# Softmax weights normalised inside their transposing: a diagonal matrix in a decoder's attention phase

## The chip, the cores and the metric

The kernel runs on one core of one Trainium2 chip, as one launch. The metric is the time of one execution on the device in microseconds (us), the median over runs. Engines are named TensorE (PE in the rows; PEld its weight loads), VectorE (DVE), ScalarE (ACT), GpSimd (POOL) and SyncE (SP).

## The reference

A decoder trunk with two layers on 1024 tokens and 16 learned meta tokens, model width 1024, in float32. Layer 0 is a diagonal state-space mixer with a gated output, layer 1 sliding-window attention; each is followed by a mixture of experts (32 experts, two for each token). The change concerns the attention alone. Cut to what matters:

```python
# 16 query heads of 64, 4 key/value heads, window 128, blocks of 128, 16 meta tokens
s_band = einsum('bnqkgd,bnskd->bnkgqs', qb, k_band) * scale     # own and previous block
s_meta = einsum('bnqkgd,bmkd->bnkgqm', qb, k_meta) * scale
s_band = where(band_ok, s_band, NEG)                             # causal, under 128 back
probs  = softmax(concatenate([sink, s_meta, s_band], -1), -1)    # one sink logit for each head
o = einsum(probs_meta, v_meta) + einsum(probs_band, v_band)
return o @ w_o + b_o
```

## The kernel before

Phases follow each other: state-space mixer, gated output, mixture of experts, projection of queries, keys and values, attention (`phase_attend`), mixture of experts. Each phase ends in a barrier of all engines, so that none starts before the last instruction of the one before.

`phase_attend` runs `NS` = 64 steps. Step `s` handles query tile `i = s // 8` (128 tokens) and pair of heads `c = s % 8`; the two heads of a pair are `r` = 0 and 1. Queries and keys lie with the 64 dimensions of head 0 on partitions 0 to 63 and those of head 1 on 64 to 127. Query tile 0 has no previous block: its steps have 144 keys (16 meta, 128 own), all others 272.

Every engine has its own written-out order, and semaphores tie them:

- TensorE, for each step `s`: `scores(s+1)` (queries times keys into `ps_s`, double buffered by step), `outputs(s-1)` (the weighted sums of the values into `ps_o`, one buffer), `transpose_weights(s)` (the weights `pr` transposed through the identity into `ps_t`). For `i >= 1` half a projection with `w_o` (24 matmuls of 512 columns) follows in steps with `c` of 3 and 6.
- VectorE: `o_lo_part(s-2)`, `scores(s+1)` (mask added, L1891, then the negated maximum, L1895), `normalize(s)` (reciprocal of the sums, L1899; both heads' weights scaled in place, L1903), and in the first eight steps the rest of a tile of `w_o` (L1929).
- ScalarE: `o_hi_part(s-2)` (L1865), `exps(s)` (two exponentials with their sums, L1848), `copy_weights(s-1)` (`ps_t` into `pt`, L1857 and L1858), and in the first eight steps a cast of `w_o`.
- GpSimd builds the identity and two masks, then writes the sink logit of each step.

In `scores` and `outputs` the matmuls of the two heads alternate. The results of head 1 in `outputs` go to partitions 64 to 127 of `ps_o`. `outputs(s-1)` waits for `pt_done`, the copy of the transposed weights; `transpose_weights(s)` for `norm_done`.

Of the kernel before, what the change touches and what calls it, by code (L numbers as in the profile page):

```python
# [12 lines left out]
ALU = mybir.AluOpType  # L13
# [6 lines left out]
N_META = 16  # L20
# [1732 lines left out]
def phase_attend(nc, t):  # L1753
# [10 lines left out]
    with ExitStack() as ctx:  # L1764
        def sb(name, shape, dt=F32):
            return ctx.enter_context(nc.sbuf_tensor("att_" + name, shape, dt))

        def ps(name, shape):
# [3 lines left out]

        ident = sb("ident", [P, P])
        mask = sb("mask", [P, SC_W])
        mask0 = sb("mask0", [P, N_META + P])
        sinks = sb("sinks", [P, N_HEADS])
        b_o = sb("b_o", [P, D])
        raw = sb("raw", [P, 2, D])
# [3 lines left out]
        pr = sb("pr", [P, 2, H2, 1 + SC_W])  # L1782
        rs = sb("rs", [P, 2, H2])
        rinv = sb("rinv", [P, 2, H2])
        pt = sb("pt", [P, 2, H2, 3 * P])
        o_hi, o_lo = (sb(f"o_{x}", [P, 2, DC, P], F32R) for x in ("hi", "lo"))
        ps_s = ps("ps_s", [P, 4, 512])
# [5 lines left out]
        small_in, bo_in, ident_step, mask_step, sink_set, bo_added, w_hi_done, w_lo_done = (  # L1793
            sem(x) for x in ("small_in", "bo_in", "ident_step", "mask_step", "sink_set", "bo_added", "w_hi_done",
                             "w_lo_done"))
        sc_mm, sm_done, nm_done, exp_done, rinv_done, norm_done, pt_mm, pt_done, pv_mm, o_hi_done, o_lo_done, y_mm, h_done = (
            sem(x) for x in ("sc_mm", "sm_done", "nm_done", "exp_done", "rinv_done", "norm_done", "pt_mm",
                             "pt_done", "pv_mm", "o_hi_done", "o_lo_done", "y_mm", "h_done"))

        def width(s):  # L1800
# [14 lines left out]
        @block.gpsimd  # L1815
        def _(pool):
            make_identity(nc, pool, ident, ident_step)

            G_ = nc.gpsimd
            G_.memset(mask[:], 0.0).then_inc(mask_step, 1)  # L1820
            G_.memset(mask0[:], 0.0).then_inc(mask_step, 1)
            pool.wait_ge(mask_step, 2)
            for own in (mask0[:, N_META:], mask[:, N_META + P:]):
                G_.affine_select(out=own, in_=own, compare_op=ALU.is_ge, fill=NEG, base=0, pattern=[[-1, P]],
                                 channel_multiplier=1).then_inc(mask_step, 1)
            G_.affine_select(out=mask[:, N_META:N_META + P], in_=mask[:, N_META:N_META + P], compare_op=ALU.is_gt,
                             fill=NEG, base=0, pattern=[[1, P]], channel_multiplier=-1).then_inc(mask_step, 1)
            pool.wait_ge(small_in, 16)
            for s in range(NS):
                c, i = s % DC, s // DC  # L1830
                if s >= 2:
                    pool.wait_ge(exp_done, 2 * (s - 1))
                G_.tensor_copy(sm[:, s % 2, :, 0:1], sinks[:, 2 * c:2 * c + 2].unsqueeze(2)).then_inc(sink_set, 1)
                if c == 1:
                    if i == 0:
                        pool.wait_ge(bo_in, 16)
                    G_.tensor_tensor(h[:, i, :], h[:, i, :], b_o[:, :], ALU.add).then_inc(bo_added, 1)
# [42 lines left out]
        @block.vector  # L1880
        def _(dve):
            V = nc.vector

            def scores(s):

                dve.wait_ge(sc_mm, s + 1)
                if s >= 2:
                    dve.wait_ge(exp_done, 2 * (s - 1))
                w = width(s)
                visible = mask if s >= DC else mask0  # L1890
                V.tensor_tensor(sm[:, s % 2, :, 1:1 + w], ps_s[:, 2 * (s % 2):2 * (s % 2) + 2, 0:w],  # L1891
                                visible[:, :].unsqueeze(1).to_broadcast([P, H2, w]), ALU.add).then_inc(sm_done, 1)
                dve.wait_ge(sm_done, s + 1)
                dve.wait_ge(sink_set, s + 1)
                V.reduce_max(nm[:, s % 2, :], sm[:, s % 2, :, 0:1 + w], AX.X, negate=True).then_inc(nm_done, 1)  # L1895

            def normalize(s):
                dve.wait_ge(exp_done, 2 * (s + 1))
                V.reciprocal(rinv[:, s % 2, :], rs[:, s % 2, :]).then_inc(rinv_done, 1)  # L1899
                dve.wait_ge(rinv_done, s + 1)  # L1900
                for r in range(H2):
                    p = pr[:, s % 2, r, 1:1 + width(s)]
                    V.tensor_scalar(p, p, rinv[:, s % 2, r:r + 1], None, ALU.mult).then_inc(norm_done, 1)  # L1903

            def o_lo_part(s):
                c, i = s % DC, s // DC
                dve.wait_ge(o_hi_done, s + 1)
                V.tensor_tensor(o_lo[:, i % 2, c, :], ps_o[:, 0:P], o_hi[:, i % 2, c, :].bitcast(F32),
                                ALU.subtract).then_inc(o_lo_done, 1)

            def add_projection(i, half):
                dve.wait_ge(y_mm, 2 * i + half + 1)
                dve.wait_ge(bo_added, i + 1)
                hs = h[:, i, 512 * half:512 * half + 512]
                V.tensor_tensor(hs, hs, ps_y[:, :], ALU.add).then_inc(h_done, 1)

            dve.wait_ge(ident_step, 2)
            dve.wait_ge(mask_step, 5)
            scores(0)
            for s in range(NS):  # L1920
                c, i = s % DC, s // DC
                if s >= 2:
                    o_lo_part(s - 2)
                if s + 1 < NS:
                    scores(s + 1)
                normalize(s)
                if s < DC:
                    dve.wait_ge(w_hi_done, s + 1)
                    V.tensor_tensor(wo_lo[:, s, :], raw[:, s % 2, :], wo_hi[:, s, :].bitcast(F32),  # L1929
                                    ALU.subtract).then_inc(w_lo_done, 1)  # L1930
                if i >= 1 and c in (4, 7):
                    add_projection(i - 1, 0 if c == 4 else 1)
            o_lo_part(NS - 2)
            o_lo_part(NS - 1)
            for half in range(2):
                add_projection(XT - 1, half)

        @block.tensor
        def _(pe):
            T = nc.tensor  # L1940

            def scores(s):
                c, i = s % DC, s // DC
                if s >= 2:
                    pe.wait_ge(sm_done, s - 1)
                outs = [ps_s[:, 2 * (s % 2) + r, :] for r in range(H2)]
                halves = [slice(r * DH, (r + 1) * DH) for r in range(H2)]
                lo, w = (max(i - 1, 0) * P, min(i + 1, 2) * P)
                for out, rows in zip(outs, halves):
                    T.matmul(out[:, N_META:N_META + w], q_t[rows, c, i * P:(i + 1) * P], k_t[rows, c // 2, lo:lo + w],  # L1950
                             start=True, stop=True)
                for out, rows in zip(outs, halves):
                    last = T.matmul(out[:, 0:N_META], q_t[rows, c, i * P:(i + 1) * P], k_t[rows, c // 2, XT * P:TOK],  # L1953
                                    start=True, stop=True)
                last.then_inc(sc_mm, 1)

            def transpose_weights(s):
                i = s // DC
                own = 1 + N_META + (P if i else 0)
                pe.wait_ge(norm_done, H2 * (s + 1))  # L1960
                if s:
                    pe.wait_ge(pt_done, s)
                for r in range(H2):
                    p = pr[:, s % 2, r, :]
                    T.transpose(ps_t[:, r, 0:P], p[:, own:own + P], ident[:])
                    if i:
                        T.transpose(ps_t[:, r, P:2 * P], p[:, 1 + N_META:1 + N_META + P], ident[:])
                    last = T.transpose(ps_t[0:N_META, r, 2 * P:3 * P], p[:, 1:1 + N_META], ident[:])
                last.then_inc(pt_mm, 1)

            def outputs(s):
                c, i = s % DC, s // DC
                pe.wait_ge(pt_done, s + 1)
                if s:
                    pe.wait_ge(o_lo_done, s)
                vc = slice((c // 2) * DH, (c // 2 + 1) * DH)
                outs = [ps_o[r * DH:(r + 1) * DH, 0:P] for r in range(H2)]
                w = [pt[:, s % 2, r, :] for r in range(H2)]
                for r in range(H2):
                    T.matmul(outs[r], v_sb[:, i, vc], w[r][:, 0:P], start=True, stop=False)  # L1980
                if i:
                    for r in range(H2):
                        T.matmul(outs[r], v_sb[:, i - 1, vc], w[r][:, P:2 * P], start=False, stop=False)
                for r in range(H2):
                    last = T.matmul(outs[r], v_sb[0:N_META, XT, vc], w[r][0:N_META, 2 * P:], start=False, stop=True)
                last.then_inc(pv_mm, 1)

            def project(i, half):
# [60 lines left out]
```

## Time and profile before

| | |
|---|---|
| time, median of 3 runs | 2638.94 us (2637.23 to 2641.3) |
| profiled execution | 2638.94 us |
| its span, first to last instruction | 2636.6 us |
| mean granted TensorE clock | 0.852 of 2.4 GHz |
| busy TensorE, weight loads | 2114.4 us (80%), 1673.9 us (63%) |
| busy VectorE, ScalarE, GpSimd | 1676.6 us (64%), 1246.0 us (47%), 569.2 us (22%) |
| attention phase | about 1490 to 1882 us of the span |
| there, 1490 to 1870: TensorE, VectorE, ScalarE, GpSimd busy | 313.95, 163.24, 144.07, 33.35 us |

Busy time is the union of an engine's instructions, matmuls with modelled ends, so that TensorE's 80% is not 80% of its peak. The clock column of a window is the granted share of 2.4 GHz; 0.50 is 1.2 GHz.

### The profile page before, as it was taken

What the parts mean: (1) busy time and instruction counts of PE and PEld (TensorE: products, weight loads), DVE (VectorE), ACT (ScalarE), POOL (GpSimd) and SP (SyncE); (2) the same over time, 40 slices, a digit from 0 to 9 for tenths busy, and PEclk for the clock granted to TensorE, in tenths of its full rate; (3) what the DMA queues carried; (4) which work ended last, traced back from release to release, by engine and by line L of the source; (5) the groups of instructions that cost most, each with busy time, mean ns of one, the idle gap of its engine ahead of it and who ended that gap; (6) DMA issues with size and microseconds to landing.
All of it is one profiled execution on the core that took longest, in us unless ns stands there. A gap on an engine that the chain in (4) does not pass through costs nothing. (4 is left out here: it accounts for less than half of the span.)

```text
span 2636.6 us, 31490 instructions
## 1 busy us (share of the span) xinstructions
PE 2114.4 (80%) x10460; PEld 1673.9 (63%) x10460; DVE 1676.6 (64%) x1657; ACT 1246.0 (47%) x1431; POOL 569.2 (22%) x737
## 2 busy tenths in 40 slices
PE   2280479983899999999289888888648999999991
PEld 2130467772778888887177656656546888888881
DVE  6988042126688888888532343443265888888885
ACT  3020241021677777777120343333315777777772
POOL 2105000012233333332111010000121112333323
PEclk7665789976899999999589877787858999999996
DMA  5818460041699999998411100000325999999985
GB/s 158 87 32 75 96 218 32 0 171 54 242 360 378 372 365 372 373 375 317 166 49 40 65 9 1 1 1 1 121 97 205 351 362 375 376 387 379 386 318 226
DMA packets 156504, 526.94 MB, mean 200 GB/s; under 512 B 37072, under 2 KB 87440, under 8 KB 105088
## 3 DMA queue, kind: packets, MB, share of 16 engines
q1 hardware_dynamic: 138000, 492.13, 54.1%
q0 software_dynamic: 18432, 33.86, 3.5%
q8 instruction: 44, 0.72, 0.1%
q14 instruction: 28, 0.23, 0.0%
HBM read 497.42 MB, written 55.71 MB: 210 GB/s over the span
## 5 line engine op out<-in xcount | busy, mean ns | idle before, releaser
L1347 DVE TENSOR_TENSOR moe_lo<-moe_raw,moe_hi 128x2048 fp32r<-128x2048 f32 x378 | 861.5, 2293 | 130.4 <-ACT moe_hi L1152 120.1
L1152 ACT CAST moe_hi<-moe_raw 128x2048 fp32r<-128x2048 f32 x374 | 714.3, 1914 | 155.9 <-PE moe_ps_g L1476 77.2
L1474 PE MATMUL moe_ps_y<-moe_hi,moe_h_hi 128*128 128x512 f32 x512 | 210.0, 410 | 13.1 <-DVE moe_h_lo L1363 13.1
L1474 PE MATMUL moe_ps_g<-moe_hi,moe_x_hi 128*128 128x512 f32 x512 | 212.7, 415 | 7.8 <-DVE moe_x_lo L1352 4.7
L1475 PE MATMUL moe_ps_g<-moe_hi,moe_x_lo 128*128 128x512 f32 x512 | 206.8, 404 | 0.0
L1476 PE MATMUL moe_ps_g<-moe_lo,moe_x_hi 128*128 128x512 f32 x512 | 206.5, 403 | 0.0
L1475 PE MATMUL moe_ps_y<-moe_hi,moe_h_lo 128*128 128x512 f32 x512 | 204.6, 400 | 0.0
L1476 PE MATMUL moe_ps_y<-moe_lo,moe_h_hi 128*128 128x512 f32 x512 | 204.0, 398 | 0.0
L1476 PE MATMUL moe_ps_u<-moe_lo,moe_x_hi 128*128 128x512 f32 x512 | 203.0, 397 | 0.0
L1475 PE MATMUL moe_ps_u<-moe_hi,moe_x_lo 128*128 128x512 f32 x512 | 202.8, 396 | 0.0
L1474 PE MATMUL moe_ps_u<-moe_hi,moe_x_hi 128*128 128x512 f32 x512 | 202.8, 396 | 0.0
L1891 DVE TENSOR_TENSOR att_sm<-att_ps_s,att_mask 128x544 f32<-128x544 f32 (+1 forms) x64 | 44.3, 691 | 200.8 <-PE att_ps_s L1953 197.9
L1159 ACT CAST moe_x_hi<-moe_ps_xt 128x1024 fp32r<-128x1024 f32 x64 | 65.0, 1016 | 209.8 <-PE moe_ps_xt L1461 209.8
L785 PE MATMUL glu_acc<-glu_w_hi,glu_z_hi 128*128 128x512 f32 (+1 forms) x288 | 115.3, 400 | 35.3 <-DVE glu_w_lo L750 31.1
L1096 POOL TENSOR_TENSOR moe_unit<-moe_mhalf 128x1 f32<-128x1 f32 x64 | 19.3, 302 | 507.0 <-DMA y_dram<-moe_y,moe_si 507.0
L1474 PEld LDWEIGHTS moe_ps_y<-moe_hi,moe_h_hi 128*128 128x128 f32 x512 | 97.7, 191 | 34.5 <-DVE moe_lo L1347 13.4
L1076 POOL COPY moe_gi<-moe_idx_in 128x1 int32 x64 | 79.0, 1234 | 186.6 <-issue 123.2
L1352 DVE TENSOR_TENSOR moe_x_lo<-moe_ps_xt,moe_x_hi 128x1024 fp32r<-128x1024 f32 x64 | 78.4, 1225 | 64.0 <-ACT moe_x_hi L1159 64.0
L1474 PEld LDWEIGHTS moe_ps_g<-moe_hi,moe_x_hi 128*128 128x128 f32 x512 | 99.8, 195 | 30.3 <-DVE moe_x_lo L1352 5.5
L786 PE MATMUL glu_acc<-glu_w_hi,glu_z_lo 128*128 128x512 f32 (+1 forms) x288 | 115.7, 402 | 0.0
L787 PE MATMUL glu_acc<-glu_w_lo,glu_z_hi 128*128 128x512 f32 (+1 forms) x288 | 114.6, 398 | 0.0
L1476 PEld LDWEIGHTS moe_ps_g<-moe_lo,moe_x_hi 128*128 128x128 f32 x512 | 98.8, 193 | 24.2
(346 smaller groups left out, 4324.6 us busy)
## 6 DMA issues: line engine op xcount, KB each, us to landing
moe_raw<-moe_w_gate SPq DMA_DIRECT2D x128, 1024.0 KB, 7.1
moe_raw<-moe_w_up SPq DMA_DIRECT2D x128, 1024.0 KB, 8.9
moe_raw<-moe_w_down SPq DMA_DIRECT2D x128, 1024.0 KB, 8.2
moe_raw<-y_dram SPq DMA_DIRECT2D x16, 1024.0 KB, 11.6
glu_w_raw<-ssm_w_glu SPq DMA_DIRECT2D x8, 1024.0 KB, 6.0
xn_dram<-moe_work SPq DMA_DIRECT2D x16, 512.0 KB, 5.4
u_dram<-ssm_reg SPq DMA_DIRECT2D x8, 520.0 KB, 5.0
ssm_reg<-u_dram SPq DMA_DIRECT2D x8, 520.0 KB, 21.1
```

The lines of the kernel that those rows point to most:

```text
L785: nc.tensor.matmul(out, zh, wh, start=(c == 0), stop=False)
L786: nc.tensor.matmul(out, zl, wh, start=False, stop=False)
L787: return nc.tensor.matmul(out, zh, wl, start=False, stop=(c == DC - 1))
L1076: G_.tensor_copy(dst[:, :], idx[:, bass.ds(c, 1)]).then_inc(ix_step, 1)
L1152: A.copy(hi[:, slot(number, k), :], raw[:, k, :]).then_inc(hi_done, 1)
L1159: A.copy(x_hi[:, :, :].rearrange("p c m -> p (c m)"), ps_xt[:, :]).then_inc(xt_hi, 1)
L1347: V.tensor_tensor(lo[:, slot, :], raw[:, k, :], hi[:, slot, :].bitcast(F32), ALU.subtract).then_inc(lo_done, 1)
L1352: V.tensor_tensor(x_lo[:, :, :].rearrange("p c m -> p (c m)"), ps_xt[:, :], x_hi[:, :, :].bitcast(F32).rearrange("p c m -> p (c m)"), ALU. ...
L1474: T.matmul(out, x_h, w_h, start=first, stop=False)
L1475: T.matmul(out, x_l, w_h, start=False, stop=False)
L1476: return T.matmul(out, x_h, w_l, start=False, stop=final)
L1891: V.tensor_tensor(sm[:, s % 2, :, 1:1 + w], ps_s[:, 2 * (s % 2):2 * (s % 2) + 2, 0:w], visible[:, :].unsqueeze(1).to_broadcast([P, H2, w]) ...
```

## The change

The weights are no longer scaled before they are transposed. VectorE writes a diagonal matrix for each head, the identity times the reciprocal of each row's sum (`diag`, 128 x 128 for each of two heads, double buffered), and the transposing becomes a plain matmul of the unscaled weights with that matrix. `divisors(s)` stands ahead of `scores(s+1)` on VectorE. The key blocks of a step are laid out as meta, own, previous, so that one mask does for all steps, and the matmuls of `scores` and `outputs` go head by head. In `scores` own and previous block are two matmuls of 128 columns where one of 256 was.

```diff
-        mask0 = sb("mask0", [P, N_META + P])
+        diag = sb("diag", [P, 2, H2, P])
...
-            G_.memset(mask0[:], 0.0).then_inc(mask_step, 1)
-            pool.wait_ge(mask_step, 2)
-            for own in (mask0[:, N_META:], mask[:, N_META + P:]):
...
-            def normalize(s):
+            def divisors(s):
                 dve.wait_ge(exp_done, 2 * (s + 1))
                 V.reciprocal(rinv[:, s % 2, :], rs[:, s % 2, :]).then_inc(rinv_done, 1)
                 dve.wait_ge(rinv_done, s + 1)
-                for r in range(H2):
-                    p = pr[:, s % 2, r, 1:1 + width(s)]
-                    V.tensor_scalar(p, p, rinv[:, s % 2, r:r + 1], None, ALU.mult).then_inc(norm_done, 1)
+                if s >= 2:
+                    dve.wait_ge(pt_mm, s - 1)
+                V.tensor_tensor(diag[:, s % 2], ident[:, :].unsqueeze(1).to_broadcast([P, H2, P]),
+                                rinv[:, s % 2, :].unsqueeze(2).to_broadcast([P, H2, P]),
+                                ALU.mult).then_inc(diag_done, 1)
...
+                divisors(s)
                 if s + 1 < NS:
                     scores(s + 1)
-                normalize(s)
...
-                for out, rows in zip(outs, halves):
-                    T.matmul(out[:, N_META:N_META + w], q_t[rows, c, i * P:(i + 1) * P], k_t[rows, c // 2, lo:lo + w],
-                             start=True, stop=True)
-                for out, rows in zip(outs, halves):
-                    last = T.matmul(out[:, 0:N_META], q_t[rows, c, i * P:(i + 1) * P], k_t[rows, c // 2, XT * P:TOK],
-                                    start=True, stop=True)
+                for r in range(2):
...
+                    T.matmul(out[:, 0:N_META], q, k[:, XT * P:TOK], start=True, stop=True)
+                    last = T.matmul(out[:, N_META:N_META + P], q, k[:, i * P:(i + 1) * P], start=True, stop=True)
+                    if i:
+                        last = T.matmul(out[:, N_META + P:SC_W], q, k[:, (i - 1) * P:i * P], start=True, stop=True)
...
-                pe.wait_ge(norm_done, H2 * (s + 1))
+                pe.wait_ge(diag_done, s + 1)
...
-                    T.transpose(ps_t[:, r, 0:P], p[:, own:own + P], ident[:])
+                    T.matmul(ps_t[:, r, 0:P], p[:, 1 + N_META:1 + N_META + P], d, start=True, stop=True)
                     if i:
-                        T.transpose(ps_t[:, r, P:2 * P], p[:, 1 + N_META:1 + N_META + P], ident[:])
-                    last = T.transpose(ps_t[0:N_META, r, 2 * P:3 * P], p[:, 1:1 + N_META], ident[:])
+                        T.matmul(ps_t[:, r, P:2 * P], p[:, 1 + N_META + P:1 + SC_W], d, start=True, stop=True)
+                    last = T.matmul(ps_t[0:N_META, r, 2 * P:3 * P], p[:, 1:1 + N_META], d, start=True, stop=True)
...
-                for r in range(H2):
-                    T.matmul(outs[r], v_sb[:, i, vc], w[r][:, 0:P], start=True, stop=False)
-                if i:
-                    for r in range(H2):
-                        T.matmul(outs[r], v_sb[:, i - 1, vc], w[r][:, P:2 * P], start=False, stop=False)
-                for r in range(H2):
-                    last = T.matmul(outs[r], v_sb[0:N_META, XT, vc], w[r][0:N_META, 2 * P:], start=False, stop=True)
+                for r in range(2):
+                    out, w = ps_o[r * DH:(r + 1) * DH, 0:P], pt[:, s % 2, r, :]
+                    T.matmul(out, v_sb[:, i, vc], w[:, 0:P], start=True, stop=False)
+                    if i:
+                        T.matmul(out, v_sb[:, i - 1, vc], w[:, P:2 * P], start=False, stop=False)
+                    last = T.matmul(out, v_sb[0:N_META, XT, vc], w[0:N_META, 2 * P:], start=False, stop=True)
```

## Rows read from the trace of the kernel before

**Rows 1.** Windows: start:end, us, busy time by engine, granted clock, DMA share, GB/s.
```profile
1490.00:1544.00 54.00, 42.48 (x254) 27.46 (x251) 33.21 (x81) 30.52 (x93) 10.04 (x22) 0.53 0.26 88
1544.00:1857.00 313.00, 260.70 (x1638) 189.66 (x1635) 127.20 (x317) 110.37 (x356) 23.31 (x56) 0.78 0.00 1
```
**Rows 2.** Waits of the attention phase: who waited for whom, us, times, longest.
```profile
PE att_ps_t L1965 <- DVE att_pr L1903: 59.5, 62, 4.0
```
**Rows 3.** Timeline of TensorE in a step: start, us, what, shapes, count.
```profile
1719.56 0.70 PE L1950 MATMUL att_ps_s<-k_t,q_t 64*128 64x256 f32 x4
...
1720.32 0.44 PE L1980 MATMUL att_ps_o<-att_pt,v_sb 128*64 128x128 f32 x4
...
1720.91 0.43 PE L1985 MATMUL att_ps_o<-att_pt,v_sb 16*64 16x128 f32 x4
1722.72 0.33 PE L1965 MATMUL att_ps_t<-att_ident,att_pr 128*128 128x128 f32 x1 [1.37 <-DVE att_pr L1903]
...
1723.21 0.27 PE L1967 MATMUL att_ps_t<-att_ident,att_pr 128*128 128x128 f32 x1
1723.32 0.27 PE L1968 MATMUL att_ps_t<-att_ident,att_pr 128*16 128x128 f32 x1
1723.52 0.70 PE L1950 MATMUL att_ps_s<-k_t,q_t 64*128 64x256 f32 x4
...
1724.52 0.33 PE L1980 MATMUL att_ps_o<-att_pt,v_sb 128*64 128x128 f32 x2 [0.17 <-ACT att_pt L1858]
```
**Rows 4.** The same timeline in a step with half the clock.
```profile
1702.28 1.23 PE L1950 MATMUL att_ps_s<-k_t,q_t 64*128 64x256 f32 x4
...
1703.67 0.69 PE L1980 MATMUL att_ps_o<-att_pt,v_sb 128*64 128x128 f32 x4
...
1704.72 0.69 PE L1985 MATMUL att_ps_o<-att_pt,v_sb 16*64 16x128 f32 x4
1706.07 0.47 PE L1965 MATMUL att_ps_t<-att_ident,att_pr 128*128 128x128 f32 x1 [0.65 <-DVE att_pr L1903]
...
1707.54 0.80 PE L1950 MATMUL att_ps_s<-k_t,q_t 64*128 64x256 f32 x2
```
**Rows 5.** The same timeline, one step of query tile 0.
```profile
1505.25 0.69 PE L1980 MATMUL att_ps_o<-att_pt,v_sb 128*64 128x128 f32 x4
...
1508.99 0.48 PE L1980 MATMUL att_ps_o<-att_pt,v_sb 128*64 128x128 f32 x2
```
**Rows 6.** Timelines of ScalarE and VectorE, the step behind rows 3.
```profile
1725.59 0.27 ACT L1865 CAST att_o_hi<-att_ps_o 128x128 fp32r<-128x128 f32 x1 [1.12 <-PE att_ps_o L1985]
...
1726.85 0.19 ACT L1848 ACTIVATION_READ_ACCUMULATOR att_pr<-att_sm,att_nm 128x1 f32 x1
...
1725.99 0.64 DVE L1903 TENSOR_SCALAR att_pr<-att_pr,att_rinv 128x272 f32<-128x272 f32 x2
```
**Rows 7.** State-space phase: timeline of TensorE; last, a window at full clock.
```profile
131.18 0.67 PE L623 MATMUL ssm_psr<-ssm_reg,ssm_vt 128*64 128x130 f32 x8
...
170.26 0.61 PE L637 MATMUL ssm_psr<-ssm_ca_ni,ssm_reg 128*16 128x128 f32 x2
170.80 0.23 PE L640 MATMUL ssm_psr<-ssm_reg,ssm_ident 16*16 16x16 f32 x2
...
290.00:300.00 10.00, 10.00 (x92) 10.00 (x91) 0.00 (x0) 3.97 (x8) 0.00 (x0) 1.00 0.25 34
```
**Rows 8.** First mixture of experts: two windows, and TensorE's groups in the first.
```profile
556.00:561.00 5.00, 2.70 (x13) 2.73 (x14) 2.48 (x2) 0.73 (x1) 0.00 (x0) 0.50 0.48 127
561.00:564.00 3.00, 2.55 (x21) 2.44 (x19) 0.72 (x1) 3.00 (x5) 0.74 (x2) 0.90 0.86 281
...
L1434 PE MATMUL moe_ps_xt<-moe_ident,moe_work 128*128 128x128 f32 x8 | 1.9, 421 | 10.2 <-DVE moe_work L1239 10.2
```
**Rows 9.** Timeline of VectorE: two maxima, one projection half between them.
```profile
1561.57 0.72 DVE L1895 TENSOR_REDUCE att_nm<-att_sm 128x2 f32<-128x546 f32 x1
...
1571.12 0.72 DVE L1895 TENSOR_REDUCE att_nm<-att_sm 128x2 f32<-128x546 f32 x1
```

More of the change, by code:

```diff
@@ L1795, in phase_attend @@
                              "w_lo_done"))
-        sc_mm, sm_done, nm_done, exp_done, rinv_done, norm_done, pt_mm, pt_done, pv_mm, o_hi_done, o_lo_done, y_mm, h_done = (
-            sem(x) for x in ("sc_mm", "sm_done", "nm_done", "exp_done", "rinv_done", "norm_done", "pt_mm",
+        sc_mm, sm_done, nm_done, exp_done, rinv_done, diag_done, pt_mm, pt_done, pv_mm, o_hi_done, o_lo_done, y_mm, h_done = (
+            sem(x) for x in ("sc_mm", "sm_done", "nm_done", "exp_done", "rinv_done", "diag_done", "pt_mm",
                              "pt_done", "pv_mm", "o_hi_done", "o_lo_done", "y_mm", "h_done"))
@@ L1820, in _ @@
             G_.memset(mask[:], 0.0).then_inc(mask_step, 1)
-            G_.memset(mask0[:], 0.0).then_inc(mask_step, 1)
-            pool.wait_ge(mask_step, 2)
-            for own in (mask0[:, N_META:], mask[:, N_META + P:]):
-                G_.affine_select(out=own, in_=own, compare_op=ALU.is_ge, fill=NEG, base=0, pattern=[[-1, P]],
-                                 channel_multiplier=1).then_inc(mask_step, 1)
-            G_.affine_select(out=mask[:, N_META:N_META + P], in_=mask[:, N_META:N_META + P], compare_op=ALU.is_gt,
+            pool.wait_ge(mask_step, 1)
+            G_.affine_select(out=mask[:, N_META:N_META + P], in_=mask[:, N_META:N_META + P], compare_op=ALU.is_ge,
+                             fill=NEG, base=0, pattern=[[-1, P]], channel_multiplier=1).then_inc(mask_step, 1)
+            G_.affine_select(out=mask[:, N_META + P:], in_=mask[:, N_META + P:], compare_op=ALU.is_gt,
                              fill=NEG, base=0, pattern=[[1, P]], channel_multiplier=-1).then_inc(mask_step, 1)
@@ L1889, in scores @@
                 w = width(s)
-                visible = mask if s >= DC else mask0
                 V.tensor_tensor(sm[:, s % 2, :, 1:1 + w], ps_s[:, 2 * (s % 2):2 * (s % 2) + 2, 0:w],
-                                visible[:, :].unsqueeze(1).to_broadcast([P, H2, w]), ALU.add).then_inc(sm_done, 1)
+                                mask[:, 0:w].unsqueeze(1).to_broadcast([P, H2, w]), ALU.add).then_inc(sm_done, 1)
                 dve.wait_ge(sm_done, s + 1)
@@ L1917, in _ @@
             dve.wait_ge(ident_step, 2)
-            dve.wait_ge(mask_step, 5)
+            dve.wait_ge(mask_step, 3)
             scores(0)
@@ L1945, in scores @@
                     pe.wait_ge(sm_done, s - 1)
-                outs = [ps_s[:, 2 * (s % 2) + r, :] for r in range(H2)]
-                halves = [slice(r * DH, (r + 1) * DH) for r in range(H2)]
-                lo, w = (max(i - 1, 0) * P, min(i + 1, 2) * P)
-                for out, rows in zip(outs, halves):
-                    T.matmul(out[:, N_META:N_META + w], q_t[rows, c, i * P:(i + 1) * P], k_t[rows, c // 2, lo:lo + w],
-                             start=True, stop=True)
-                for out, rows in zip(outs, halves):
-                    last = T.matmul(out[:, 0:N_META], q_t[rows, c, i * P:(i + 1) * P], k_t[rows, c // 2, XT * P:TOK],
-                                    start=True, stop=True)
+                for r in range(2):
+                    rows = slice(r * DH, (r + 1) * DH)
+                    out = ps_s[:, 2 * (s % 2) + r, :]
+                    q = q_t[rows, c, i * P:(i + 1) * P]
+                    k = k_t[rows, c // 2, :]
+                    T.matmul(out[:, 0:N_META], q, k[:, XT * P:TOK], start=True, stop=True)
+                    last = T.matmul(out[:, N_META:N_META + P], q, k[:, i * P:(i + 1) * P], start=True, stop=True)
+                    if i:
+                        last = T.matmul(out[:, N_META + P:SC_W], q, k[:, (i - 1) * P:i * P], start=True, stop=True)
                 last.then_inc(sc_mm, 1)
@@ L1958, in transpose_weights @@
                 i = s // DC
-                own = 1 + N_META + (P if i else 0)
-                pe.wait_ge(norm_done, H2 * (s + 1))
+                pe.wait_ge(diag_done, s + 1)
                 if s:
                     pe.wait_ge(pt_done, s)
-                for r in range(H2):
-                    p = pr[:, s % 2, r, :]
-                    T.transpose(ps_t[:, r, 0:P], p[:, own:own + P], ident[:])
+                for r in range(2):
+                    p, d = pr[:, s % 2, r, :], diag[:, s % 2, r, :]
+                    T.matmul(ps_t[:, r, 0:P], p[:, 1 + N_META:1 + N_META + P], d, start=True, stop=True)
                     if i:
-                        T.transpose(ps_t[:, r, P:2 * P], p[:, 1 + N_META:1 + N_META + P], ident[:])
-                    last = T.transpose(ps_t[0:N_META, r, 2 * P:3 * P], p[:, 1:1 + N_META], ident[:])
+                        T.matmul(ps_t[:, r, P:2 * P], p[:, 1 + N_META + P:1 + SC_W], d, start=True, stop=True)
+                    last = T.matmul(ps_t[0:N_META, r, 2 * P:3 * P], p[:, 1:1 + N_META], d, start=True, stop=True)
                 last.then_inc(pt_mm, 1)
@@ L1976, in outputs @@
                 vc = slice((c // 2) * DH, (c // 2 + 1) * DH)
-                outs = [ps_o[r * DH:(r + 1) * DH, 0:P] for r in range(H2)]
-                w = [pt[:, s % 2, r, :] for r in range(H2)]
-                for r in range(H2):
-                    T.matmul(outs[r], v_sb[:, i, vc], w[r][:, 0:P], start=True, stop=False)
-                if i:
-                    for r in range(H2):
-                        T.matmul(outs[r], v_sb[:, i - 1, vc], w[r][:, P:2 * P], start=False, stop=False)
-                for r in range(H2):
-                    last = T.matmul(outs[r], v_sb[0:N_META, XT, vc], w[r][0:N_META, 2 * P:], start=False, stop=True)
+                for r in range(2):
+                    out, w = ps_o[r * DH:(r + 1) * DH, 0:P], pt[:, s % 2, r, :]
[3 more added lines that the diff above has]
+                    last = T.matmul(out, v_sb[0:N_META, XT, vc], w[0:N_META, 2 * P:], start=False, stop=True)
                 last.then_inc(pv_mm, 1)
```

## The prediction

> **What bounds the kernel now.** I read the page first. Only `phase_attend` is changed, and it ends in a barrier, so time won or lost in it reaches the end unchanged. The windows give its clock and its DMA share (0.26 and 0.00), so nothing here waits for memory [rows 1]. Next the waits of this phase, where the one wait of TensorE that repeats is that of the transposes for the normalised weights, 59.5 us in 62 steps [rows 2]. Then the timeline of one step, once at each level of TensorE's clock. At 2.4 GHz a step takes 3.96 us (1719.56 to 1723.52): scores 0.76, weighted sums (`outputs`) 0.95, an idle gap of 1.45, transposes 0.80 [rows 3]. (A stage behind another kind of matmul starts 0.07 before the modelled end of the last one, so the weighted sums end at 1720.91 + 0.43 - 0.07 = 1721.27.) At 1.2 GHz a step takes 5.26: 1.39, 1.67, a gap of 0.73, 1.47 [rows 4]. A step of the first query tile, at 1.2 GHz, takes 3.74 [rows 5].
>
> The gap is a chain. VectorE does mask add and maximum of step s+1 before it normalises step s, though the exponentials of s were ready a step earlier. So the transposes of s wait for the scores of s+1, the mask add, the maximum, and 0.64 us of scaling. Half a gap per step, then, is order and not work.
>
> **The change, part by part.**
>
> *Order on VectorE.* `divisors(s)` now precedes `scores(s+1)`, and needs only the exponentials of s. In a step at 2.4 GHz these end 2.52 us after the weighted sums began (1724.52 to 1727.04) [rows 3, 6]. The reciprocal and `diag` follow. `diag` is one instruction over 256 elements a partition; the trace has no such one. From below it is nothing, from above the 0.64 us of the two scalings over 272 elements each that it replaces [rows 6]. I take 0.4, and it does not matter: it is due only when the next weighted sums are over, 2 us later. What queues behind it is the mask add of s+1, which then starts at about the time when the new scores are ready. The gap of 1.45 (0.73) goes. The price of this part is nothing, hidden under TensorE; if that cover were gone it would be 0.4 a step.
>
> *Transposes become f32 matmuls.* A transpose is one pass in the records (x1 for each), a plain f32 matmul two (x4 for two heads) [rows 3]. A pass of 128 columns takes 0.109 us at 2.4 GHz and 0.213 at 1.2 (the stage is 6 x 0.109 + 0.15, or 6 x 0.213 + 0.19). With fresh weights each time two-pass matmuls (L652 and L653, 130 columns) keep that rate: 92 passes in 10 us [rows 7]. So the stage has 12 passes and a longer first weight load: 12 x 0.109 + 0.20 = 1.51 (was 0.80), and 12 x 0.213 + 0.29 = 2.85 (was 1.47). From below the cost is nothing, if passes hid in the gap; at 2.4 GHz they nearly do.
>
> *Scores by head.* Before, the heads alternate; now one head's three matmuls precede the other's. The two heads sit in different halves of the array's rows. Does the order cost the overlap? A row says no: in the state-space phase four passes of one half are issued before four of the other, and the eight together take 0.67 us, four slots [rows 7]. I take it as kept. The 256 columns are split into 2 x 128, the same streaming; the 16 meta columns now come first, so that one more weight load (0.11, or 0.21) is not covered: 0.76 becomes 0.87, 1.39 becomes 1.60. Bounds: nothing, and a full loss of overlap, 4 x 0.109 + 2 x 0.11 = 0.66.
>
> *Weighted sums by head.* Here the order does cost. The meta matmul holds 16 partitions, the others 128. Each change between the two kinds costs a drain: 0.10 at 2.4 GHz (1720.91 against the last slot's end) and 0.14 at 1.2, plus 0.05 on the first weight load. The state-space phase shows it at every alternation of 128*16 and 16*16, the next one starting 0.07 before the modelled end (170.26 + 0.61, then 170.80) [rows 7]. Before, there are 6 slots and 2 changes: 6 x 0.109 + 2 x 0.15 = 0.95. Now own, previous and meta of one head end before the other head begins, so nothing is left to pair: 12 slots and 4 changes, 12 x 0.109 + 4 x 0.15 = 1.91; at 1.2 GHz 12 x 0.213 + 4 x 0.195 = 3.34 (was 1.67). The Trainium skill (TensorEngine Tiling, Key Properties) says that changing the tiling mode, not just the tile, drains TensorE, while tiles of one mode run independently; the trace agrees with both halves, and it is the rule that speaks against this change. If changes were free, this stage would be 0.6 shorter.
>
> *The new step.* At 2.4 GHz 0.87 + 1.91 + 1.51 = 4.29. The weighted sums of s need the copy of the transposed weights, 1.20 after the last pass (1723.32 to 1724.52) [rows 3]; 0.20 + 0.87 of that is covered, so 0.13 is waited: 4.42, against 3.96. At 1.2 GHz 1.60 + 3.34 + 2.85 = 7.8, the copy hidden, against 5.26. ScalarE's own chain is level with that at 2.4 GHz: the cast 2.0 after the sums' start (1.07 now, plus 0.96), the exponentials 1.45 more (1725.59 to 1727.04), and a copy of at most 0.9 (the 1.20 less the 0.27 of the pass) [rows 6]. For the first query tile at 1.2 GHz: 1.18 + 8 x 0.213 + 0.78 + 8 x 0.213 + 0.29 = 5.65, against 3.74.
>
> *One mask less* takes a memset and a select off GpSimd before the first step: -0.5 us.
>
> *The clock.* Up to 1544, where the first projection comes, 0.53 of full clock is granted, behind it 0.78 on average [rows 1]. The step of rows 3 follows a projection and is at 2.4 GHz, that of rows 4 is at 1.2: projections bring the full clock, steps with a gap lose it again. I keep 1.2 GHz for the first 12 steps. Behind them the new step at 2.4 GHz leaves TensorE waiting for 0.13 us, where 1.45 of 3.96 was idle. So I expect few falls: 4 of 51 steps at 1.2 GHz.
>
> *The sum.* First tile: 8 x (5.65 - 3.74) = +15. Steps 8 to 11: 4 x (7.8 - 5.26) = +10. Then 313 us of now hold 51 steps and 14 projection halves [rows 1]; a half adds 9.55 - 3.96 = 5.6 [rows 9], 78 in all, which leaves 4.61 per step. All at 2.4 GHz would be 51 x (4.42 - 4.61) = -10; four at 1.2 GHz add 4 x 3.4 = +14. Together +29. The profiled execution took 2638.94 us (2636.6 of span and 2.3 around it), which is also the median: 2668.
>
> **The rivals.**
>
> *The clock falls as often as now.* It would if the switches and drains (0.6 us a step) are read as idleness. With 44% of the time at 1.2 GHz (0.78 on average), 51 x 4.42 + 78 = 304 us of full-clock work takes 304 / (0.56 + 0.44 x 4.42 / 7.8) = 376, +63 instead of +3. In all +88: 2727; half of it, 2697, is as likely. For it: the clock does fall in steps with work in them. Against: those had the gap.
>
> *The 16-column weights are a mode of their own.* As transposes 128*16 follow 128*128 at 0.11 without a drain [rows 3]; no row shows it for plain f32 ones. If they drain, four changes a step add 0.6 at 2.4 and 0.8 at 1.2 GHz, over 63 steps +40: 2708.
>
> *The full clock throughout, and faster.* It decides if the clock is at 2.4 GHz from step 1 on: then 8 x (3.4 - 3.74) - 4 x 0.84 - 10 = -16, 2623. (3.4 is 1.47 + 0.86 + about 1.05, by the same slots.) For it: every stage gets denser. Against: in the first 12 steps 0.53 was granted though TensorE was busy for 42.5 of 54 us [rows 1]. The Trainium skill (TensorE: Matmul & The Clock Gate, Part 4) says that transposes do not count as busy for the clock in the way of matmuls; by it, diag matmuls would lift the clock and this rival would be the likeliest. This trace disagrees: 556 to 561 holds 13 transposes and nothing else on TensorE at 0.50, and 561 to 564 is granted 0.90 [rows 8].
>
> *The heads overlap all the same, and faster.* If the second head's wide matmuls ran beside the first head's, as in the state-space phase, the sums would stay near 0.95 and a step at 2.4 GHz would be 0.95 + 1.30 + 1.20 = 3.45. That is 51 x (3.45 - 4.61) = -59, against +5 and +3 at the start: about 2588. Against: those eight passes are of one kind, with no drain between.
>
> *The wait is replaced, nothing moves.* `diag` or the copy late by a few tenths, the clock a bit better: within 0.2%.
>
> **How the numbers follow.** Forecast 0.50, clock as now 0.22, drains of the 16-column weights 0.12, full clock 0.07, overlap 0.03, nothing moves 0.06. What this kernel's measurement can tell from no change is about 0.2%, 5.3 us. Slower 0.85 (the first three and a rest), same 0.07, faster 0.08. The likeliest case alone is 2650 to 2685. The range goes from 2642, with the start's +25 halved and the rest at -10, to 2715, which holds the drains and most of the first rival.
>
> **What would show it.** Steps of 4.4 us at 2.4 GHz and 7.8 at 1.2; the wait of TensorE for VectorE in this phase gone from the list, one for ScalarE's copy in its place; the weighted sums 1.9 us long, with gaps on both sides of the 16-row passes; the transposing stage 1.5 us; about 5.6 us steps at the start. Wrong if the stage of the sums stays under 1.3 us, if 128*16 passes have drains around them, or if the granted clock of 1490 to 1544 is over 0.7. The other phases should not move.

## The result, and the profile after

The changed kernel takes 2683.14 us, median of 4 runs (2681.4 to 2686.24), against 2638.09 for the kernel before beside it (2633.28 to 2641.3). The ratio is 1.0173, with a 95% interval of 1.0158 to 1.0187: 45 us slower, as forecast in sign, where 29 were forecast. The profiled span is 2682.4 us.

Where the 45.8 us between the two spans lie is seen from landmarks. VectorE's last addition of a projection starts at 1925.80 and not at 1882.66, so 43 of them are inside the attention phase; the stretch behind it is 2.7 us longer, which I leave as noise. Up to the maximum of step 12 the phase has lost 26 us, from there to that of step 63 another 15, in its tail 2.

Windows of the changed kernel (columns as in [rows 1]):

```profile
1490.00:1544.00 54.00, 50.90 (x200) 28.50 (x200) 28.43 (x53) 21.95 (x67) 6.84 (x13) 0.50 0.27 87
1544.00:1857.00 313.00, 313.00 (x1977) 222.93 (x1976) 128.70 (x246) 99.61 (x329) 22.76 (x53) 0.95 0.00 1
1580.00:1897.00 317.00, 317.00 (x2105) 226.61 (x2104) 138.12 (x264) 105.96 (x350) 23.13 (x55) 1.00 0.00 1
```

In the records TensorE is busy without a pause, and behind the first projection half (the window from 1580) the full clock is granted to the end, where [rows 1] had 0.78 behind 1544. Still the phase is longer: the clock went up and the work went up more. The waits say the same; TensorE's former one of 59.5 us [rows 2] is down to the first step:

```profile
PEld att_ps_t L1963 <- issue: 28.5, 127, 0.4
PEld att_ps_o L1980 <- issue: 25.4, 128, 0.3
...
PE att_ps_t L1963 <- DVE att_diag L1900: 3.2, 1, 3.2
```

"Issue" in front of L1963 (the wide transposing matmuls) and L1980 (the meta sums), twice a step each, is time in which nothing the profile shows was waited for. It stands where the kind of matmul changes. TensorE's timeline at 2.4 GHz shows both. It begins with the sums of the second head (L1977 own, L1979 previous, L1980 meta), then come the transposing (L1963, L1965, L1966), the scores (L1950 meta, L1951 own, L1953 previous) and the next sums:

```profile
1764.85 0.43 PE L1977 MATMUL att_ps_o<-att_pt,v_sb 128*64 128x128 f32 x2
1765.12 0.38 PE L1979 MATMUL att_ps_o<-att_pt,v_sb 128*64 128x128 f32 x2
1765.43 0.43 PE L1980 MATMUL att_ps_o<-att_pt,v_sb 16*64 16x128 f32 x2
1765.79 0.49 PE L1963 MATMUL att_ps_t<-att_diag,att_pr 128*128 128x128 f32 x2
1766.12 0.39 PE L1965 MATMUL att_ps_t<-att_diag,att_pr 128*128 128x128 f32 x2
1766.43 0.39 PE L1966 MATMUL att_ps_t<-att_diag,att_pr 128*16 128x128 f32 x2
1766.75 0.49 PE L1963 MATMUL att_ps_t<-att_diag,att_pr 128*128 128x128 f32 x2
1767.08 0.39 PE L1965 MATMUL att_ps_t<-att_diag,att_pr 128*128 128x128 f32 x2
1767.39 0.39 PE L1966 MATMUL att_ps_t<-att_diag,att_pr 128*16 128x128 f32 x2
1767.72 0.39 PE L1950 MATMUL att_ps_s<-k_t,q_t 64*128 64x16 f32 x2
1767.96 0.35 PE L1951 MATMUL att_ps_s<-k_t,q_t 64*128 64x128 f32 x1
1767.97 0.39 PE L1950 MATMUL att_ps_s<-k_t,q_t 64*128 64x16 f32 x2
...
1768.83 0.43 PE L1977 MATMUL att_ps_o<-att_pt,v_sb 128*64 128x128 f32 x2
```

Read against [rows 3]: the sums come as x2, x2, x2 and again, one head behind the other, where each row was x4. From the start of their stage to that of the next it takes 1.88 us (it was 0.95). The transposing takes 1.93 (0.80), the scores 1.11 (0.76). Together 4.92 us, all of it work or drain: the step was 3.96 with 1.45 idle. Between L1965 at 1766.12 and L1966 at 1766.43 lie 0.31 us for two passes of 0.109, so 0.09 is a drain; about the same (0.32 less 0.22) stands in front of the second L1963. And the second head's L1950 starts at 1767.97, 0.25 behind the first head's.

At 1.2 GHz, in the last step ahead of the first projection, the starts of the second head's sums, of the transposing, of the scores and of the next sums:

```profile
1551.25 0.69 PE L1977 MATMUL att_ps_o<-att_pt,v_sb 128*64 128x128 f32 x2
...
1552.91 0.80 PE L1963 MATMUL att_ps_t<-att_diag,att_pr 128*128 128x128 f32 x2
...
1556.29 0.61 PE L1950 MATMUL att_ps_s<-k_t,q_t 64*128 64x16 f32 x2
...
1558.32 0.69 PE L1977 MATMUL att_ps_o<-att_pt,v_sb 128*64 128x128 f32 x2
```

The transposing takes 3.38 us and the scores 2.03, and the whole step 8.73 between two maxima, against 5.26 in [rows 4]. In the first tile a step is 6.16, against 3.74 in [rows 5]. Its rows, where a head has only own and meta block, four passes in each stage:

```profile
1515.95 0.69 PE L1980 MATMUL att_ps_o<-att_pt,v_sb 16*64 16x128 f32 x2
1516.57 0.69 PE L1977 MATMUL att_ps_o<-att_pt,v_sb 128*64 128x128 f32 x2
...
1520.33 0.62 PE L1950 MATMUL att_ps_s<-k_t,q_t 64*128 64x16 f32 x4
1520.78 0.78 PE L1951 MATMUL att_ps_s<-k_t,q_t 64*128 64x128 f32 x4
```

In the scores the heads run side by side (x4). In the sums, with as many passes for each head, they do not (x2): the wide sums of head 1 start 0.62 behind the meta sums of head 0.

### The profile page after: what moved, and what is told of

Same layout as the page of the kernel before. It is cut to its first block and busy times, and to the rows that moved or that the text cites. A ratio compares the mean times of both kernels' runs of the same rounds, so it can differ in the third digit from the quotient of the medians.

```text
span 2682.4 us, 32669 instructions
## 1 busy us (share of the span) xinstructions
PE 2226.1 (83%) x11052; PEld 1744.2 (65%) x11052; DVE 1691.0 (63%) x1593; ACT 1242.7 (46%) x1431; POOL 569.7 (21%) x735
## 5 line engine op out<-in xcount | busy, mean ns | idle before, releaser
L1096 POOL TENSOR_TENSOR moe_unit<-moe_mhalf 128x1 f32<-128x1 f32 x64 | 20.4, 318 | 508.5 <-DMA y_dram<-moe_y,moe_si 508.5
L1863 ACT CAST att_o_hi<-att_ps_o 128x128 fp32r<-128x128 f32 x64 | 17.0, 265 | 226.3 <-PE att_ps_o L1980 226.3
L1079 POOL TENSOR_TENSOR moe_unit<-moe_mhalf 128x1 f32<-128x1 f32 x128 | 113.6, 888 | 10.8 <-POOL moe_gi L1076 0.2
```

The lines of the kernel that those rows point to most:

```text
L1079: G_.tensor_tensor(unit[:, 0:1], mhalf[:, :], mhalf[:, :], ALU.mult)
```

## The experiments

Two questions. Which of the losses are real, and what forces them: drains between kinds of matmul, the order by head as such, or the second passes? And what was the reordering on VectorE worth? "Step" is the distance of two maxima of VectorE in steady steps at 2.4 GHz. In every kernel below except the kernel before and e9_scores_by_head_four_passes these steps are at full clock behind the first projection half.

**e1_sums_alternate.** The changed kernel, with the heads alternating in the sums:

```diff
-                for r in range(2):
-                    T.matmul(out, v_sb[:, i, vc], w[:, 0:P], start=True, stop=False)
...
+                for r in range(H2):
+                    T.matmul(outs[r], v_sb[:, i, vc], w[r][:, 0:P], start=True, stop=False)
+                if i:
+                    for r in range(H2):
+                        T.matmul(outs[r], v_sb[:, i - 1, vc], w[r][:, P:2 * P], start=False, stop=False)
+                for r in range(H2):
+                    last = T.matmul(outs[r], v_sb[0:N_META, XT, vc], w[r][0:N_META, 2 * P:], start=False, stop=True)
```

> The changed kernel, with the matmuls of the weighted sums alternating between the heads again, as before the change. If the drains between 128-partition and 16-partition matmuls force one head behind the other, the stage falls from 1.88 us to 0.95 at 2.4 GHz and from 3.3 to 1.67 at 1.2, the step from 4.92 to about 4.0, and the whole by 51 x 0.93 + 12 x 1.4, some 64 us, to about 2620: under the kernel before. If a wait takes its place (the copy of the weights, ScalarE's chain), the step stays at 4.4 or more and the time over 2645.

Measured: 2621.91 us, 0.9949 of before (0.993 to 0.9968). The step is 3.99. The loss in the sums alone is more than the whole slowdown: without it the change is a small gain.

**e4_sums_two_then_two.** Alternation or drains? The wide matmuls go by head here:

```diff
+                for r in range(H2):
+                    T.matmul(outs[r], v_sb[:, i, vc], w[r][:, 0:P], start=True, stop=False)
+                    if i:
+                        T.matmul(outs[r], v_sb[:, i - 1, vc], w[r][:, P:2 * P], start=False, stop=False)
+                for r in range(H2):
+                    last = T.matmul(outs[r], v_sb[0:N_META, XT, vc], w[r][0:N_META, 2 * P:], start=False, stop=True)
```

> The changed kernel, but in the weighted sums the two wide matmuls of head 0, then the two of head 1, then both meta matmuls: the order is still head by head among the wide ones, but there are two changes of kind and not four. If the drains are what serialises the heads, this is as fast as full alternation: stage 0.95 us, time about 2620. If it is the head-by-head order itself, only two drains are saved: stage 1.6 us, time about 2665.

Measured: 2621.05 us, 0.9946 (0.9925 to 0.9967), step 4.00. TensorE's timeline of this kernel:

```profile
1743.40 0.45 PE L1978 MATMUL att_ps_o<-att_pt,v_sb 128*64 128x128 f32 x4
1743.67 0.40 PE L1980 MATMUL att_ps_o<-att_pt,v_sb 128*64 128x128 f32 x4
1743.99 0.43 PE L1982 MATMUL att_ps_o<-att_pt,v_sb 16*64 16x128 f32 x4
1744.36 0.49 PE L1963 MATMUL att_ps_t<-att_diag,att_pr 128*128 128x128 f32 x2
```

The rows are x4 again, 0.45 us for four passes, and the stage takes 0.96. So head by head costs nothing here; a meta matmul between the wide ones of the two heads does, as it makes TensorE drain first. The edit also shortens what one head has in a row, from six passes to four. That this is not the cause is seen in the first tile of the changed kernel, where each head has four and the heads follow each other all the same, 1515.95 and 1516.57 above.

**e2_meta_weights_wide.** The meta block is transposed with 128 columns of weights; the further 112 result rows are not used, and the output is the same.

```diff
-                    last = T.matmul(ps_t[0:N_META, r, 2 * P:3 * P], p[:, 1:1 + N_META], d, start=True, stop=True)
+                    last = T.matmul(ps_t[:, r, 2 * P:3 * P], p[:, 1:1 + P], d, start=True, stop=True)
```

> The changed kernel, but the meta block is transposed with 128 columns of weights instead of 16 (the further 112 rows of the result are not used), so that all twelve passes of the transposing stage are of one kind. If the 128*16 passes are a mode of their own, four drains of 0.10 us go (0.14 at 1.2 GHz), the stage falls from 1.93 to about 1.52 us, and the time by 25 to 30 us, to about 2655. If the stage is long for the weight loads of two-pass matmuls, it stays at 1.93 or grows, and the time stays at 2683.

Measured: 2647.49 us, 1.004 (1.0021 to 1.0058), step 4.52. The transposing stage:

```profile
1758.05 0.49 PE L1963 MATMUL att_ps_t<-att_diag,att_pr 128*128 128x128 f32 x2
...
1758.82 0.39 PE L1963 MATMUL att_ps_t<-att_diag,att_pr 128*128 128x128 f32 x2
...
1759.59 0.39 PE L1950 MATMUL att_ps_s<-k_t,q_t 64*128 64x16 f32 x2
```

1.54 us against 1.93, with more weights loaded: drains, not loads. The 1.3% against the changed kernel (1.004 to 1.0173) is 35 us where the drains' own sum was 25 to 30; the full clock came two steps ahead of the first projection here (a mean of 0.64 in step 10). The next three distances of maxima are 4.53, 4.52 and 10.12 us, where the changed kernel has 8.73, 8.73 and 13.70, so that the earlier clock is worth about 10 us and covers the rest.

**e5_scores_two_then_two.** In the scores, own and previous block of each head go ahead of both meta matmuls.

```diff
+                for out, q, k in parts:
+                    T.matmul(out[:, N_META:N_META + P], q, k[:, i * P:(i + 1) * P], start=True, stop=True)
+                    if i:
+                        T.matmul(out[:, N_META + P:SC_W], q, k[:, (i - 1) * P:i * P], start=True, stop=True)
+                for out, q, k in parts:
+                    last = T.matmul(out[:, 0:N_META], q, k[:, XT * P:TOK], start=True, stop=True)
```

> The changed kernel, but in the scores own and previous block of head 0, then those of head 1, then both meta matmuls. In the changed kernel head 1 starts 0.25 us behind head 0, at the moment when head 0 has three passes left. If a head starts only once no more than three passes of the other wait, then here, with four wide passes for each head, head 1 starts within 0.02 us, the stage falls from 1.11 to about 0.87 us at 2.4 GHz, the step from 4.92 to about 4.68, the time by 12 to 16 us. If the order by head itself costs the stagger, head 1 starts 0.2 us late or more, and the time stays.

Measured: 2665.47 us, 1.0102 (1.0069 to 1.0135), step 4.80.

```profile
1774.03 0.50 PE L1950 MATMUL att_ps_s<-k_t,q_t 64*128 64x128 f32 x4
1774.36 0.40 PE L1952 MATMUL att_ps_s<-k_t,q_t 64*128 64x128 f32 x4
1774.58 0.30 PE L1954 MATMUL att_ps_s<-k_t,q_t 64*128 64x16 f32 x4
1775.03 0.43 PE L1978 MATMUL att_ps_o<-att_pt,v_sb 128*64 128x128 f32 x2
...
1774.62 0.36 ACT L1856 COPY att_pt<-att_ps_t 16x256 f32<-16x256 f32 x1
```

Four passes of each head run side by side and the stagger is gone. The scores end near 1774.81 (1774.58 + 0.30 - 0.07), but the sums start at 1775.03. They wait for ScalarE's copy, which ends at 1774.98 and which the longer scores of the changed kernel had hidden. So the step gains 0.12 and not 0.24. Only the step behind a projection half, where the copy is done in time, takes 4.59.

**e9_scores_by_head_four_passes.** The same question put to the kernel before, with its two matmuls (four passes) per head:

```diff
                 for out, rows in zip(outs, halves):
                     T.matmul(out[:, N_META:N_META + w], q_t[rows, c, i * P:(i + 1) * P], k_t[rows, c // 2, lo:lo + w],
                              start=True, stop=True)
-                for out, rows in zip(outs, halves):
```

> The kernel before with one edit: in the scores both matmuls of head 0 (256 columns and 16) stand ahead of both of head 1, four passes for each head. If the order by head costs nothing as long as no more than three passes of the other head wait, head 1 starts within 0.02 us of head 0, the step stays at 3.96 us and the time within 0.2% of before. If the order by head costs in itself, as the changed kernel's 0.25 us stagger could be read, each step grows by 0.2 us or more (the scores head the chain into the gap), and the time by 12 us.

Measured: 2636.06 us, 1.0004 (0.9991 to 1.0016), step 3.98. No difference. The rows are x4, as with alternating heads; at 1.2 GHz, beside the 1.23 of [rows 4]:

```profile
1723.00 1.23 PE L1950 MATMUL att_ps_s<-k_t,q_t 64*128 64x256 f32 x4
```

**e6_diag_behind_the_scores.** VectorE's order alone is undone in the changed kernel.

```diff
-                divisors(s)
                 if s + 1 < NS:
                     scores(s + 1)
+                divisors(s)
```

> The changed kernel with its one cheap part undone: VectorE makes the diagonal matrix behind the mask add and maximum of the next step, as it normalised before. The chain of scores 1.11, mask add 0.73, maximum 0.72, reciprocal and diagonal 0.6 ends 0.2 or 0.3 us behind the weighted sums, so the step grows by that alone, from 4.92 to about 5.2 us, the time by 12 to 18 us: in the changed kernel the new order is worth 0.27 us a step, since longer sums fill what was the gap. If the order is worth the whole former gap also here, the step is over 6 us and the time over 2740.

Measured: 2698.42 us, 1.0239 (1.0192 to 1.0286), step 5.21, 0.29 more. One of its four runs took 2753.01. TensorE's wait for VectorE is back, and small:

```profile
PE att_ps_t L1963 <- DVE att_diag L1900: 14.8, 52, 3.2
```

By this the dearer stages would have filled most of the gap of 1.45 us by themselves.

**e3_order_alone.** The kernel before, with this one edit:

```diff
+                normalize(s)
                 if s + 1 < NS:
                     scores(s + 1)
-                normalize(s)
```

> The kernel before, with one edit: VectorE normalises step s ahead of the mask add and maximum of step s+1. If the gap of 1.45 us was only order, the step at 2.4 GHz goes from 3.96 us to 3.4 or 3.5 (then ScalarE's chain of cast, exponentials and copy binds) and at 1.2 GHz from 5.26 to about 4.6, the time by some 30 us to about 2608. If the normalised weights are late anyway because the exponentials are, the time stays within 5 us of 2638.

Measured: 2552.55 us, 0.9682 (0.965 to 0.9715): 84 us under before by this ratio, where 30 were expected (81 against 2633.63, the median of the kernel before beside it). The step is 3.41, within what was expected. What was not is the clock: behind step 11 no step falls to 1.2 GHz.

```profile
1530.00:1770.00 240.00, 206.26 (x1666) 154.55 (x1664) 144.07 (x326) 110.10 (x364) 23.64 (x57) 1.00 0.00 1
```

The kernel before spends 314 us from the maximum of step 12 to that of step 63. That is 51 steps and 13 projection halves (the fourteenth, of step 62, follows the last maximum); at 3.96 and 5.6 throughout they would be 275. The other 39 us are the price of its falls, which I had left in. This kernel takes 237 for the same: 28 less for the shorter steps, 39 for the falls, and 10 as a projection half adds 4.84 and not 5.6 (TensorE's wait for the copy goes in such a step). VectorE's and ScalarE's loop sets the 3.41:

```profile
1703.50 0.73 DVE L1891 TENSOR_TENSOR att_sm<-att_ps_s,att_mask 128x544 f32<-128x544 f32 x1 [2.57 <-PE att_ps_s L1953]
1704.26 0.72 DVE L1895 TENSOR_REDUCE att_nm<-att_sm 128x2 f32<-128x546 f32 x1
...
1706.17 0.17 DVE L1899 RECIPROCAL att_rinv<-att_rs 128x2 f32<-128x2 f32 x1 [0.40 <-ACT att_pr L1848]
1706.37 0.63 DVE L1903 TENSOR_SCALAR att_pr<-att_pr,att_rinv 128x272 f32<-128x272 f32 x2
1706.92 0.72 DVE L1891 TENSOR_TENSOR att_sm<-att_ps_s,att_mask 128x544 f32<-128x544 f32 x1
```

Mask add, maximum, (exponentials on ScalarE,) reciprocal, scaling, and the next mask add 3.42 us behind the first.

**e7_diag_without_losses.** The changed kernel with scores and sums alternating and the meta block transposed wide (the edits of e1 and e2, and the scores looped over the blocks with the heads inside): the diagonal matrix and the new order are left.

> The changed kernel with all three losses taken out: scores and weighted sums alternate between the heads, and the meta block is transposed with 128 columns of weights. Left are the diagonal matrix with two-pass matmuls and the new order. Step at 2.4 GHz 0.87 + 0.95 + 1.52, and 0.13 of waiting for the copy: 3.45 us, level with the kernel before with the new order alone (3.41). At 1.2 GHz the second passes show: 4.4 us a step in the first tile against 3.26 there. Time some 12 us over that kernel, about 2565. If the diagonal matrix were worth something by itself, it would be under 2552.

Measured: 2572.56 us, 0.9763 (0.9728 to 0.9798), steps of 3.35 to 3.54 us, 8 us over the expected time. The three stages of a step:

```profile
1761.22 0.40 PE L1950 MATMUL att_ps_s<-k_t,q_t 64*128 64x16 f32 x4
...
1762.09 0.44 PE L1980 MATMUL att_ps_o<-att_pt,v_sb 128*64 128x128 f32 x4
...
1763.04 0.49 PE L1965 MATMUL att_ps_t<-att_diag,att_pr 128*128 128x128 f32 x2
...
1764.57 0.40 PE L1950 MATMUL att_ps_s<-k_t,q_t 64*128 64x16 f32 x4
```

0.87, 0.95 and 1.53: what the prediction had for the scores and, without drains, for the transposing, and the old value for the sums. The matrix itself buys nothing: 20 us over e3_order_alone. 8 of them are lost up to the maximum of step 12, at 1.2 GHz (4.41 a step against 3.26), and 13 behind it, mostly in the steps with a projection half (9.09 against 8.25): there TensorE waits for nothing, and the second passes show in full, while in the other steps they fill the wait for the copy.

**e8_scores_two_ahead** and **e10_two_ahead_exps_first.** The kernel before, with TensorE a step further ahead; in the second ScalarE also takes the exponentials first.

```diff
             scores(0)
+            scores(1)
...
-                if s + 1 < NS:
-                    scores(s + 1)
+                if s + 2 < NS:
+                    scores(s + 2)
```

```diff
+                exps(s)
                 if s >= 2:
                     o_hi_part(s - 2)
-                exps(s)
```

> The kernel before, with TensorE issuing the scores two steps ahead and not one; VectorE keeps its order. The gap goes in another way, since mask add and maximum no longer wait for scores issued just before. The loop of e3_order_alone (mask add, maximum, exponentials, scaling, 3.41 us) is broken; ScalarE's chain of cast, exponentials and copy is left, about 3.25 us. Time about 2545, a little under the new order alone. If the loop of 3.41 was not what bound there, the step stays at 3.4 and the time at 2552.

> e8_scores_two_ahead, and ScalarE takes the exponentials of step s ahead of the cast of the sums of s-2. There the exponentials waited for the sums, 3.13 us a step. Now they can run under the sums, and TensorE's own loop is left: sums 0.95, transposes 0.8, 1.20 from the last pass to the next sums, 2.95 us. Time some 8 us under e8_scores_two_ahead, about 2532. If the maximum is late for the earlier exponentials, the step stays at 3.1 and so does the time.

Measured: 2540.9 us, 0.9638 (0.9597 to 0.9678), step 3.13; and 2534.21 us, 0.9619 (0.9607 to 0.9632), step 3.02. The second is the fastest, 3.8% under the kernel before. The second interval lies within the first, so that the last reordering's own gain is seen in the step (0.11) and not surely in the time. It fell short of the 2.95 expected, as VectorE's maximum is now late for ScalarE:

```profile
ACT att_pr L1848 <- DVE att_nm L1895: 27.4, 55, 2.1
```

## Why the prediction was right in sign and short in size

**The gap and what fills it.** As forecast, the new order took the wait for the normalised weights away at no cost (`diag` takes 0.42 us, 0.4 taken), and dearer stages took its place. The order was worth 0.29 us of the step in the changed kernel, and 0.55 us of the step in the kernel before, where with the clock it brings 84 us.

**The weighted sums.** 1.88 us against 1.91 forecast, from the drains between 128-partition and 16-partition matmuls. Shown by e4, where the order by head stays and the loss goes. The rule of the Trainium skill (TensorEngine Tiling, Key Properties) held: a change of mode drains, tiles of one mode run side by side (0.96 us for the stage in e4 against 1.88).

**The transposing: the step that failed.** "So the stage has 12 passes and a longer first weight load: 12 x 0.109 + 0.20 = 1.51" was measured at 1.93. The second passes were sized rightly, as e7's 1.53 and e2's 1.54 show; four drains were missing. The rival "The 16-column weights are a mode of their own" had them, at 0.6 a step and a chance of 0.12: the 16-column weights of a plain f32 matmul are a kind of their own. They cost 0.42 and not 0.6, as the 0.05 on a first load was counted for each. I had argued from the transposes, which follow each other with 128 and 16 columns at 0.11 us [rows 3]. The Trainium skill (TensorEngine Tiling, Gotcha 2) lists transpose mode with FP32 input as exclusive with column tiling. That would explain why a transpose of 16 columns needs no change of mode and a matmul of 16 columns does; the runs show the drains of the one and the lack of them for the other, not the reason.

**The scores: a smaller miss of the same kind.** "I take it as kept", said of the overlap of the heads, gave 0.87; 1.11 was measured. The row that I took it from has four passes for each half (and halves of the array's columns, not of its rows), the changed kernel six. With four passes the heads overlap, by e5 and e9; with six the second head starts 0.25 us late, when the first has three passes left. The bound that I had put on it (0.66) held.

**The copy.** The 0.13 us of waiting was not there, since the longer scores covered it; e5 brings 0.12 of it back. With 0.42, 0.24, -0.13 and -0.03 the forecast 4.42 becomes the measured 4.92.

**The clock.** "So I expect few falls: 4 of 51 steps at 1.2 GHz": there was none behind the first projection half, only this half itself was partly at 1.2 GHz (13.70 us between two maxima, 10.71 later). The rival in which it falls as often as now is refuted, and so is the one with the full clock from step 1 on (0.50 was granted up to 1544).

**The sum.** Start: +26, +25 forecast, though by luck, as errors cancel. The steps were dearer than I had them (6.16 and 8.73 for 5.65 and 7.8), but the first two maxima follow at 2.45 and 4.24 us, the first comes 1.4 us earlier, and only the last two of the four steps 8 to 11 had reached the full price. Steps 12 to 63: +15, where the forecast had -10 and +14, so +4. A count was wrong in it: the window holds 13 projection halves and not 14 (13 x 24 of their matmuls start in it), which takes 5.6 us off and leaves -2. Of the 17 us from there to +15, 51 x 0.50 = 25 come from the step, 2.5 from halves that add 5.79 and not 5.6, and -11 from the falls (3 us instead of 14). The tail adds 2, and 2.7 lie outside the phase. So the 0.50 of the step is what the forecast lacked, and a little under half of it came back through the clock. That the total of +29 was not further off is in part owed to the miscount.

**Named tests.** Of the three signs of being wrong, two did not show: the stage of the sums is over 1.3 us and the clock of the start under 0.7. The third, "if 128*16 passes have drains around them", came true. The wait for ScalarE's copy that was to take the place of the old one did not (0.9 us in all).

## What to carry to other kernels

Before an engine's wait is traded for more work on TensorE, try the order of the waiting engine alone: here moving one call was worth 3.2%, and what came with it in the change cost 4.9 points of the time before (0.9682 to 1.0173). Group matmuls by kind (rows and columns of the array that they take), and put no small one between large ones of different heads; among matmuls of one kind the order of the heads did not matter here with four passes for each head, and cost 0.25 us with six. And when the clock falls in waiting steps, price a removed wait with the falls that it removes.

## What the runs showed of the hardware that was not expected

A plain f32 matmul with 128*16 weights drains TensorE on both sides when it stands among 128*128 ones, 0.09 us at 2.4 GHz for each change; as transposes the same shapes show none (1723.21 and 1723.32 in [rows 3]).

TensorE ran a second head's passes beside the first's as long as three or fewer of the first stood waiting; with five it held the second head back until three were left. Shown for four and six passes; other numbers were not tried.

VectorE's `diag` takes 0.42 us, but 2.63 when GpSimd adds the output bias to `h` (128x1024) at the same time. In the changed kernel:

```profile
1746.83 2.38 POOL L1835 TENSOR_TENSOR h<-h,att_b_o 128x1024 f32<-128x1024 f32 x1
1746.86 2.63 DVE L1900 TENSOR_TENSOR att_diag<-att_ident,att_rinv 128x256 f32<-128x256 f32 x1
```

It ends just behind GpSimd's instruction. Seven of the 64 `diag` take 2.60 us or more, each beside one of GpSimd's eight such additions, and TensorE waits for none of them (its only wait for `diag` is that of the first step). That the addition causes it was not tried apart.

TensorE kept its full clock in steps with idle time: in e3_order_alone it is idle for 0.9 of 3.41 us a step (waiting for the copy) and, behind step 11, never falls to 1.2 GHz, while the kernel before, idle for 1.45 of 3.96, does.
